# Gate products of a merge moved into two attention heads, with three small reorderings

**Profile.** How to read it: one execution, slowest core, us unless ns; L and a number is a source line. 1 busy time by engine, 2 the same in 40 slices (tenths; PEclk the granted TensorE clock), 3 DMA queues, 4 the chain that set the end, 5 groups by cost and what they waited for, 6 DMA issues and landing times.

```text
span 3272.6 us, 25313 instructions
## 1 busy us (share of the span) xinstructions
PE 2906.4 (89%) x8587; PEld 1450.9 (44%) x8587; DVE 1098.1 (34%) x2156; ACT 585.9 (18%) x1213; POOL 217.6 (7%) x205
## 2 busy tenths in 40 slices
PE   7897997979999988998985799999792999999994
PEld 4332444434444445555553444444461444444442
DVE  4774524533320013555556310230442111111113
ACT  1111012024330002443443200002300000000000
POOL 3232101200000000000000000000002000000002
PEclk8898998989999999999996899999785999999997
DMA  5000201121210010000000301211053799999987
GB/s 155 33 0 26 77 0 39 64 56 43 80 51 20 0 42 20 20 20 20 19 36 16 122 39 52 97 70 40 20 215 107 266 332 345 332 330 335 342 325 287
DMA packets 183634, 367.72 MB, mean 112 GB/s; under 512 B 10516, under 2 KB 58000, under 8 KB 183536
## 3 DMA queue, kind: packets, MB, share of 16 engines
q1 hardware_dynamic: 168000, 315.54, 27.4%
q0 software_dynamic: 10928, 34.21, 3.1%
q10 hardware_dynamic: 4608, 16.78, 1.3%
HBM read 320.86 MB, written 45.65 MB: 112 GB/s over the span
## 4 chain that ended last, share of the span: by engine, by line
PE 70%; DVE 13%; issue 8%; ACT 3%; DVEq 2%; POOL 2%; DMA 1%; POOLq 1%; ACTq 0%; SPq 0%
PE psum L179 62%; DVE ho_mx L1683 2%; ACT e L1526 2%; DVEq L1682 2%; PE psum L853 1%; DVE wmix L1683 1%; DVE wmix L2118 1%; PE psum L809 1%; PE psum L980 1%; PE psum L1291 1%; POOLq L659 1%; POOL xr L660 1%; DVE qkv L1683 1%; DMA xin<-in_x_dram 1%; DVE qkv L2089 0%
## 5 line engine op out<-in xcount | busy, mean ns | idle before, releaser
L179 PE MATMUL psum<-regA,ring 128*128 128x512 f32 x1536 | 676.6, 600 | 9.2 <-issue 6.3
L179 PE MATMUL psum<-ring,regA 128*128 128x384 f32 (+1 forms) x1280 | 463.2, 517 | 15.5 <-ACT qkv L1485 13.7
L179 PEld LDWEIGHTS psum<-regA,ring 128*128 128x128 f32 x1536 | 294.0, 193 | 387.3 <-issue 387.3
L179 PE MATMUL psum<-slots,xgT 128*128 128x512 f32 x1024 | 447.3, 595 | 1.4 <-DVE xgT L2315 1.4
L179 PEld LDWEIGHTS psum<-ring,regA 128*128 128x128 f32 x1280 | 242.1, 194 | 212.4 <-issue 72.0
L179 PEld LDWEIGHTS psum<-slots,xgT 128*128 128x128 f32 x1024 | 193.0, 191 | 232.9 <-issue 231.1
L179 PE MATMUL psum<-slots,aT 128*128 128x512 f32 x512 | 225.1, 592 | 0.9 <-DVE aT L2329 0.9
L179 PE MATMUL psum<-regB,ring 128*128 128x512 f32 x512 | 222.3, 592 | 0.0
L2315 DVE TENSOR_TENSOR xgT<-psum,cols 128x1024 f32<-128x1024 f32 x32 | 39.2, 1225 | 470.0 <-PE psum L1291 415.5
L179 PEld LDWEIGHTS psum<-regB,ring 128*128 128x128 f32 x512 | 97.3, 190 | 122.5 <-issue 122.5
L179 PEld LDWEIGHTS psum<-slots,aT 128*128 128x128 f32 x512 | 94.9, 190 | 108.7 <-issue 108.7
(11 more groups left out here) (477 smaller groups left out, 2709.5 us busy)
## 6 DMA issues: line engine op xcount, KB each, us to landing
slots<-in_w_gate_up_dram SPq DMA_DIRECT2D x64, 2048.0 KB, 14.8
slots<-in_w_down_dram SPq DMA_DIRECT2D x32, 2048.0 KB, 9.8
ring<-in_w_in_dram SPq DMA_DIRECT2D x40, 512.0 KB, 5.7
ring<-in_w_in_dram SPq DMA_DIRECT2D x8, 2048.0 KB
y_scratch<-ys ACTq DMA_DIRECT2D x32, 512.0 KB, 8.3
x_scratch<-xr SPq DMA_DIRECT2D x24, 512.0 KB, 2.6
ring<-in_w_out_dram SPq DMA_DIRECT2D x4, 2048.0 KB
xr<-x_scratch SPq DMA_DIRECT2D x16, 512.0 KB, 3.9
```

The source lines that it names most:

```text
L179: last = nc.tensor.matmul(o, l, r, start=(n == 0), stop=(n == len(terms) - 1))
```

**Timings so far.**

| what | us |
|---|---|
| median of 3 runs | 3272.86 (3271.15 to 3281.18) |
| the profiled execution's own time | 3274.34 |
| its span | 3272.6 |
| TensorE busy in the span | 2906.4 (89%) |
| VectorE busy | 1098.1 (34%) |
| ScalarE busy | 585.9 (18%) |
| state-space part, input of the second state to the last filler | 91 to 353 |
| first sixteen projections | 1156.3 to 1260 |
| head 6, head 7 (first scores to last values) | 1715.4 to 1787.0, 1787.0 to 1846.3 |
| wait of TensorE for the normed rows of the last head, before their transposes at 1851.5 | 5.17 |
| second merge to the first product of the output projection | 1853.3 to 2080.8 |

**Computes.**

```python
# first block, branch b: 8 groups of complex states (two halves of four), output y = C h + d * x
# second block
h = rms_norm(x, norm_mix)
lru_in, lru_gate, q, k, v, g_lru, g_attn = split(h @ w_in, ...)   # seven times 1024 columns
...
y_lru  = (gelu(lru_gate) * hr) @ w_lru_o
o_attn = diff_attention(q, k, v, ...)                             # 8 heads, blocks of 128 queries
y_attn = o_attn @ w_attn_o
mixed = sigmoid(g_lru) * y_lru + sigmoid(g_attn) * y_attn
x = x + mixed @ w_out
x = x + memory_cross_attention(x, mem, ...)
x = x + hierarchical_moe(...)
```

**Change tried.**

- State space: VectorE takes the output of the first four states (`branch_y(0)`) before it begins the sixth state, not after it. TensorE makes filler 0 before the second state's input.
- The first sixteen projections go alternately to `pair[2]` and `pair[3]`.
- The scores' products go by column half first, then by the two maps.
- The gate products of chunks 0 to 5 of the second merge, twelve halves of 8 products, stand in the query blocks 0 to 5 of heads 6 and 7; chunk 6 comes after head 7's last values, chunk 7 after the transposes of its rows. All eight Tanh results are kept. The merge loop then makes only the branch's products. The weights' loads are reordered to suit.
- The rows of the memory are loaded later and turned after the first block of the output projection.

```diff
@@ buffers
-        mth = [at(f"mth{n}", [P, SEQ], S0 + 4096 * n) for n in range(2)]
-        mtmp = at("mtmp", [P, SEQ], S0 + 8192)
+        mth = [at(f"mth{n}", [P, SEQ], S0 + 4096 * n) for n in range(KT)]
+        mtmp = at("mtmp", [P, SEQ], S0 + 36864)
+        EARLY = 6
+        merge_pair = [pair[(2, 3, 1, 0)[m % 4]] for m in range(KT)]
@@ loads
+            sp.wait_ge(S("head_free"), 48 * HEADS)
+            slot_load(sp, 0, w2, GATE_A)
             sp.wait_ge(S("head_free"), 48 * HEADS + 48)
-            slot_load(sp, 0, I["w_attn_o_2"][0], 0)
-            slot_load(sp, 1, w2, GATE_A)
+            slot_load(sp, 1, w2, GATE_A + HALF)
+            sp.wait_ge(S("wt_turned"), 8 * HEADS)
+            slot_load(sp, 2, I["w_attn_o_2"][0], 0)
             sp.wait_ge(once("heads_done"), nth("heads_done", 1))
-            slot_load(sp, 2, I["w_attn_o_2"][0], HALF)
-            slot_load(sp, 3, w2, GATE_A + HALF)
+            slot_load(sp, 3, I["w_attn_o_2"][0], HALF)
+            slot_load(sp, 0, I["w_out_2"][0], 0)
+            slot_load(sp, 1, I["w_out_2"][0], HALF)
+            sp.wait_ge(S("merged"), KT + 5)
             for t in range(2):
                 sp.dma_start(mrow[t], I["mem_2"][0, t * P:(t + 1) * P, :]).then_inc(S("vectors_in"), 16)
-            slot_load(sp, 0, I["w_out_2"][0], 0)
-            slot_load(sp, 1, I["w_out_2"][0], HALF)
@@ TensorE, state space
             for s in range(ST):
                 j, f = s % 4, s // 4
+                if s == 0:
+                    filler(0)
                 if s + 1 < ST:
                     state_input(s + 1)
-                for u in range(FILL_AT[s], FILL_AT[s + 1]):
+                for u in range(max(1, FILL_AT[s]), FILL_AT[s + 1]):
                     filler(u)
@@ TensorE, attention
+            def gate_terms(m, c):
+
+                return [(ring[:, m // 4, k, (m % 4) * P:(m % 4 + 1) * P], regA[:, k, c * HALF:(c + 1) * HALF])
+                        for k in range(KT)]
+
+            def early_gate(n):
+
+                if n in (0, 8):
+                    slot_ready(pe, n // 8)
+                pe.wait_ge(S("qkv_taken"), 8 * HEADS + 1 + n)
+                products(pair[2][:, 0:HALF], gate_terms(n // 2, n % 2)).then_inc(S("gate_made"), 1)
+                if n == 7:
+                    slot_done(pe, 0)
@@
-                for m in range(2):
-                    for c in range(0, n, HALF):
+                for c in range(0, n, HALF):
+                    for m in range(2):
@@
-                    if projects:
+                    if gates is None:
                         if j > 4:
                             pe.wait_ge(S("qkt_taken"), (h + 1) * 4 + j - 4)
                         project(h + 2, j, par)
+                    elif j < EARLY:
+                        if j > 4 and norms:
+                            pe.wait_ge(S("qkt_taken"), (h + 1) * 4 + j - 4)
+                        early_gate(gates + j)
@@
             for h in range(2):
                 for t in range(NT):
-                    project(h, t, h)
+                    project(h, t, h, pair[2 + t % 2])
@@
-            attend(HEADS - 2, 0, projects=False)
-            attend(HEADS - 1, 1, norms=False, projects=False)
+            attend(HEADS - 2, 0, gates=0)
+            attend(HEADS - 1, 1, norms=False, gates=EARLY)
+            pe.wait_ge(S("exp_done"), 8 * HEADS + 1)
+            for c in range(2):
+                last = products(pair[1][:, c * HALF:(c + 1) * HALF], gate_terms(6, c))
+            last.then_inc(S("merge_g"), 1)
             turn_o(HEADS - 1)
-            merge(KT, ((0, 1), (2, 3)), (lambda: pe.wait_ge(S("ot_taken"), HEADS + 1),
-                                          lambda: pe.wait_ge(S("exp_done"), 8 * HEADS + 1)))
+            for c in range(2):
+                last = products(pair[0][:, c * HALF:(c + 1) * HALF], gate_terms(7, c))
+            last.then_inc(S("merge_g"), 1)
+            slot_done(pe, 1)
+            for m in range(KT):
...
+                for c in range(2):
+                    last = products(merge_pair[m][:, c * HALF:(c + 1) * HALF],
+                                    [(ring[:, 2 + m // 4, k, (m % 4) * P:(m % 4 + 1) * P],
+                                      regB[:, k, c * HALF:(c + 1) * HALF]) for k in range(KT)])
+                last.then_inc(S("merge_y"), 1)
@@ the output projection
                     last.then_inc(S("o_rows_ready"), 1)
+                    if t == 0:
+                        turn_mem_rows()
@@ ScalarE, a block of heads 6 and 7
-                    if projects:
+                    if gates is None:
                         project(h + 2, j, par)
+                    elif j < EARLY:
+                        early_gate(gates + j)
@@
+            def early_gate(n):
+
+                act.wait_ge(S("gate_made"), n + 1)
+                nc.scalar.activation(mth[n // 2][:, (n % 2) * HALF:(n % 2 + 1) * HALF], pair[2][:, 0:HALF], ACT.Tanh,
+                                     scale=0.5).then_inc(S("qkv_taken"), 1)
@@ VectorE, state space
                 re, im = gr[s % 2], gi[s % 2]
+                if s == 5:
+                    branch_y(0)
                 v.wait_ge(S("bx_ready"), s + 1)
...
                 if s == 2:
                     rope_tables()
-                if s == 5:
-                    branch_y(0)
```

More of the change, by code:

```diff
@@ L1011, in _, with project @@
                                          lambda: pe.wait_ge(S("i_taken"), KT + 1)))
-            def project(h, t, par):
+            def project(h, t, par, o=None):
                 if t == 0:
                     pe.wait_ge(S("head_full"), h * 48 + 48)
-                pe.wait_ge(S("qkv_taken"), h * 8 + t + 1)
-                products(pair[2][:, 0:384],
+                if o is None:
+                    o = pair[2]
+                    pe.wait_ge(S("qkv_taken"), h * 8 + t + 1)
+                elif h * 8 + t:
+                    pe.wait_ge(S("qkv_taken"), h * 8 + t)
+                products(o[:, 0:384],
                          [(regA[:, k, t * P:(t + 1) * P], ring[:, par].rearrange("p k n -> p (k n)")[:, k * 384:(k + 1) * 384])
@@ L1070, in turn_o, with attend @@
                 last.then_inc(S("ot_turned"), 1)
-            def attend(h, par, first=False, norms=True, projects=True):
+            def attend(h, par, first=False, norms=True, gates=None):
                 for j in range(NT):
@@ L1085, in attend @@
                     if j >= 4 and norms:
-                        turn_qk(h + 1, 1 - par, j - 4, (h + 2) * 8 + j + 1 if projects else 8 * HEADS)
+                        turn_qk(h + 1, 1 - par, j - 4,
+                                (h + 2) * 8 + j + 1 if gates is None else 8 * HEADS + min(j + 1, EARLY))
                 turn_weights(h, NT - 1)
@@ L1100, in _ @@
             attend(HEADS - 3, 1)
-            attend(HEADS - 2, 0, projects=False)
-            attend(HEADS - 1, 1, norms=False, projects=False)
-            turn_o(HEADS - 1)
-            merge(KT, ((0, 1), (2, 3)), (lambda: pe.wait_ge(S("ot_taken"), HEADS + 1),
-                                          lambda: pe.wait_ge(S("exp_done"), 8 * HEADS + 1)))
[L1107 to L1112, removed]
+            attend(HEADS - 2, 0, gates=0)
@@ new lines, in _ @@
+            for m in range(KT):
+                if m % 4 == 0:
+                    slot_ready(pe, 2 + m // 4)
+                if m == 0:
+                    pe.wait_ge(S("ot_taken"), HEADS + 1)
+                    pe.wait_ge(S("o_taken"), 8 * HEADS + 1)
+                    pe.wait_ge(S("qkv_taken"), 8 * HEADS + 1 + 2 * EARLY)
+                elif m in (2, 3):
+                    pe.wait_ge(S("merge_t"), KT + m - 1)
+                elif m >= 4:
+                    pe.wait_ge(S("merged"), KT + m - 3)
+                for c in range(2):
[3 more added lines that the diff above has]
+                last.then_inc(S("merge_y"), 1)
+                if m % 4 == 3:
+                    slot_done(pe, 2 + m // 4)
@@ L1114, in _, with turn_mem_rows @@
+            def turn_mem_rows():
+                for t in range(2):
+                    pe.wait_ge(S("mrow_normed"), t + 1)
+                    for k in range(KT):
+                        last = nc.tensor.transpose(pair[2 + t][:, k * P:(k + 1) * P], mrow[t][:, k * P:(k + 1) * P], ident)
+                    last.then_inc(S("m2_turned"), 1)
             slot_ready(pe, 0)
@@ L1470, in _, with merge_gates @@
                     nc.scalar.activation(sq, sq, ACT.Sqrt, scale=-1.0).then_inc(S("root_ready"), 1)
-            def merge_gates(count0):
+            def merge_gates():
                 for m in range(KT):
-                    act.wait_ge(S("merge_g"), count0 + m + 1)
+                    act.wait_ge(S("merge_g"), m + 1)
                     if m >= 2:
-                        act.wait_ge(S("merged"), count0 + m - 1)
+                        act.wait_ge(S("merged"), m - 1)
                     nc.scalar.activation(mth[m % 2], pair[2 * (m % 2) + 1], ACT.Tanh, scale=0.5
```

(28 more changed lines are left out.)

**Effect.** Change in run time: -3.3%.

The changed kernel took 3166.8 us (median of 4, 3160.5 to 3174.6) against 3274.1 for the kernel before (median of 4, 3271.2 to 3281.2): the ratio is 0.9666, 95% interval [0.9645, 0.9687], 107.3 us off.

A forecast was written before the change was run, and what follows sets the result against it. The stretches touched were taken as bound by TensorE or its waits; 26 (state space) + 15 (projections) + 61 (second merge, net of the heads) = 102 us off 3272.9, about 3171 us; range 3157 to 3195.

The forecast's parts named there:

- The forecast was 27: Heads 6 and 7, slot by slot with the chunks in them: head 6 grows by about 8 us, head 7 by 19.
- The sum forecast for the whole part was 61 us: Second merge: 88 us leave its path with what clock comes back, part returns in heads 6 and 7; net 61 us.
- Tanh between two Exps needed no table load: ScalarE: Exp and Tanh follow each other elsewhere without a table load, so none was expected.
- The strongest way to slower: Heads 6 and 7: chunks ahead of transposes hold the chain, each costing 11.5 us or more, not 2.3; near 3285 us.
- State-space part, forecast 26 us: Earlier take of four states' output, 15 us and 2 more; moved filler, some 9 us; together 26 us.
- 2 us more because the first products after the wait would not run at the half clock: State-space part, TensorE's products after the wait for VectorE's take: 2 us on top of that wait's 15 us.
- First sixteen projections, forecast 15 us: Two PSUM pairs spare the second projection's wait for ScalarE, 8.6 us up to the third, and 13 pauses, 7 us.
- the pause: First sixteen projections: 0.57 us at each of the other 13, all gone, 7 us.
- The 8.3 us up to the third projection: First projections: the second need not wait for ScalarE, 8.6 us up to the third.
- The order of the score products and the later memory rows: Score products' new order and later transposes of the memory rows: counted as nothing.

**Why the prediction was right, and where its terms were off.**

The main cause of the 107 us is that gate products of the second merge, twelve half chunks of 8 products (82.4 us of TensorE's time), moved from a stretch in which TensorE was idle for only 0.4 us into the last two attention heads, 6 and 7, in which it was idle for 58 of 131 us. With this part put back (the gates, and with them the place of the memory rows' transposes) the kernel took 3229.6 us in place of 3166.8. (The kernel before took 3274.1 us beside the changed one and 3276 to 3279 us beside those with parts put back; a figure "by the ratios" below takes each kernel's ratio to it instead of its time.) Without chunks the two heads take 131.0 us, with them 159.2, so 28.2 of 82.4 us came back. The forecast was 27, worked out for each query block: where a chunk stands, the block takes TensorE's own sum instead of waiting for the chain scores, maximum, Exp, weights, transposes, values.

- **Why so little came back.** In the blocks that took chunks (0 to 5 of both heads) TensorE's idle time fell from 40.6 to 2.6 us, and its other work from 43.5 to 27.7 us, as the granted clock in them rose from 0.64 and 0.67 of full speed to 1.00 and 0.98: 38.0 us of chunk work went into waits and 15.8 us were paid by the clock. It is not the new order of the score products: with that order and no chunks the same blocks had 44.9 us of work, at 0.64 and 0.63. The windows on these blocks show it, two of the kernel before and two of the kernel after (stretch, length, busy of TensorE, its weight loads, VectorE, ScalarE, GpSimd, granted clock, DMA); blocks 6 and 7, without chunks, stayed at 46.5 us (46.8 before).
```profile
1715.36:1763.21 47.85, 22.20 (x94) 13.22 (x93) 31.62 (x76) 16.53 (x47) 0.00 (x0) 0.64 0.14 50
1787.04:1823.31 36.27, 21.33 (x87) 12.45 (x86) 20.11 (x54) 14.14 (x45) 0.00 (x0) 0.67 0.00 1
...
1663.88:1720.28 56.40, 54.95 (x190) 27.53 (x190) 33.56 (x79) 20.42 (x55) 0.00 (x0) 1.00 0.02 5
1743.80:1800.06 56.26, 55.16 (x182) 27.18 (x181) 22.05 (x57) 17.73 (x51) 0.00 (x0) 0.98 0.00 1
```
- **The cost is not in proportion to what is moved.** With half of each chunk's products left out the kernel took 3143.1 us: the first 41.2 us of chunk work cost the heads 5.1 us, the second 41.2 us cost 23.1.
- **The rest of that part.** The 5.17 us wait for the last head's normed rows vanished under chunk 6, 3.2 us of memory-row transposes left the path ahead of the output projection and came back as 1.8 us behind its first block. The sum forecast for the whole part was 61 us, the traces show 61.7, and putting it back cost 62.7 (61 by the ratios).
- **Tanh between two Exps needed no table load.** In heads 6 and 7 of the trace after, ScalarE has twelve Tanh of 0.60 us and not one table load. The first of them stands between these two Exps:
```profile
1665.78 0.36 ACT L1588 ACTIVATE e<-psum,ho_nm 128x128 f32<-128x128 f32 x1
...
1671.47 0.60 ACT L1546 ACTIVATE mth<-psum 128x512 f32<-128x512 f32 x1 [3.84 <-PE psum L179]
...
1675.69 0.47 ACT L1588 ACTIVATE e<-psum,ho_nm 128x256 f32<-128x256 f32 x1 [0.48 <-DVE ho_nm L1749]
```
  The forecast took that from Exp and Tanh standing side by side in another stage. The Trainium skill, "ScalarE: Activation LUTs", section "Table sets: the hidden batching unit", lists tanh in the set of exp; the trace agrees. Loads of 1.28 us, as this kernel has around its square roots, two for each chunk, would by estimate have been 31 us more on ScalarE.
- **The strongest way to slower did not come.** The fear was that a chunk ahead of the head's transposes holds the chain back, at 11.5 us or more for each, which was put at an end near 3285 us (twelve times 11.5 less the 27 counted gives 3282). A chunk cost 2.35 us (28.2 / 12). The first one of each head stood in the 7.7 us wait for the last head's normed rows: 0.62 us of it are left in head 6, nothing in head 7.
- **State-space part, forecast 26 us.** With VectorE's take of the first four states' output put back behind the sixth state the kernel took 3182.5 us, 15.7 more; with the first filler put back behind the second state's input it took 3176.4 us, 9.6 more. Together that is 25.3 us (21 by the ratios, and the filler's share alone is within the noise of the times). The traced stretch shrank by 29.8 us, more than the parts explain; in the traces of the kernels with both parts in place, its length was 281.7, 284.2, 285.4 and 287.6 us against 311.6 before, and the changed kernel's own trace is the shortest of these. It was 300.8 us with the take put back and 292.7 with the filler put back, 16 and 8 us above the mean of the four, so the traces show both. What failed is the step "2 us more because the first products after the wait would not run at the half clock": they took 5.28 us before, 3.62 us in the trace after, but 5.32 us in two other kernels that have the same instructions there and the same 2.77 us wait (the merge part put back, and half chunks). In two more (the projections or the filler put back) they took 3.62 us, but the three fillers ahead of the wait took 22.56 us (a granted clock of 0.92 with the projections put back) in place of 20.87 (1.00). Only the changed kernel's own trace has both short, so those 2 us are not reliably the change's.
- **First sixteen projections, forecast 15 us.** They go alternately to two PSUM pairs. Too small: with one PSUM pair for all sixteen again the kernel took 3187.5 us, 20.7 more (20 by the ratios), and the traces show 18.0. The term that was mis-sized is the pause. It was taken at the 0.57 us of idle time that the row shows, but a projection every 6.00 us against one every 5.21 us is 0.79. A row's 5.43 us is the time to the end of its last product, and in an unbroken run the next one starts before that (ends of products are modelled in the trace, starts are not). 13 pauses are 10.3 us, not 7. The 8.3 us up to the third projection were forecast at 8.6. The Trainium skill, "TensorE: Matmul & The Clock Gate", section "Step-by-step: what each phase is for", says that the drain of one product overlaps the filling of the next. The difference of 0.22 us (5.43 less 5.21) has the sign of that; how much of it is the drain no run here shows.
- **The order of the score products and the later memory rows** were counted as nothing. Heads 0 to 5, with the new order in all of them, took 450.7 us against 449.8. No kernel was run for the order alone or for the memory rows alone.

The range of 3157 to 3195 us held the measured 3166.8; the 4.2 us to the forecast of 3171 are about what the projections gave beyond their term (3 to 5 us), and within the spread of single runs (3160.5 to 3174.6).

**What to carry to other kernels.**

Look for work without a near deadline in stretches where TensorE is the limit, and move it into stretches that wait on a chain through other engines; cost it block by block as the longer of the engine's sum and the chain, since the first half of what is moved may be nearly free and the second half may not be (5 and 23 us here). When an in-order engine makes another one wait, ask whether what is waited for stands behind unrelated work in its queue: moving one 1.3 us operation ahead of a state's work was worth 14 to 16 us. A pause between runs of products can cost more than its idle time in the timeline (0.79 us where 0.57 is shown here): compare start to start.

**What the runs showed of the hardware that was not expected.**

- The granted clock is not the same in every trace at the same place. Behind the same 2.77 us wait, the first four products (eight records) of the fifth state's output took 3.62 us in three traces (the changed kernel, and those with the projections or the filler put back), at a granted clock of 1.00, and 5.32 us in two others (the merge part put back, and half chunks), at 0.67. Each is one trace of one kernel; four of the five have the same instructions in the whole state-space part. A saving that rests on the clock at one place should be read from several traces. The Trainium skill, "TensorE: Matmul & The Clock Gate", section "What's actually happening", says of the start of a kernel that the number of products at the lower clock differs between runs of the same kernel; here the difference stands some 230 us into it.
- Time that is bought back by the clock can be large: the small transposes and products of twelve query blocks went from 43.5 to 27.7 us with nothing done to them but company. The eight transposes of the last head's rows took 1.97 us before, at a granted clock of 0.50 (the 1.2 GHz level), after an idle time of 7.68 us, and 1.09 us after, at 1.00, 0.62 us behind a chunk's products.
```profile
1723.53 1.97 PE L1069 MATMUL psum<-ident,obuf 128*128 128x128 f32 x8 [7.68 <-DVE obuf L1683]
...
1672.05 1.09 PE L1094 MATMUL psum<-ident,obuf 128*128 128x128 f32 x8 [0.62 <-DVE obuf L1749]
```
- With half chunks the clock in heads 6 and 7 was 0.87 and 0.90, with whole ones 0.95 in both, with none 0.71 and 0.76.
